# Hybrid attention layer on eight cores: second norm on VectorE, eight chunk buffers, later epilogue steps, slot 0's keys on VectorE

**Trace summary.** How to read it: one execution, slowest core, us unless ns; L and a number is a source line. 1 busy time by engine, 2 the same in 40 slices (tenths; PEclk the granted TensorE clock), 3 DMA queues, 4 the chain that set the end, 5 groups by cost and what they waited for, 6 DMA issues and landing times.

```text
span 2614.1 us, 56448 instructions; the slowest of 8 cores (2596.2 to 2614.1 us)
## 1 busy us (share of the span) xinstructions
PE 2387.2 (91%) x20428; PEld 1346.7 (52%) x20428; DVE 1297.3 (50%) x2634; ACT 1288.6 (49%) x1453; POOL 556.1 (21%) x440
## 2 busy tenths in 40 slices
PE   2678899999997999999999999999999999999896
PEld 1244455555554555555555555555555555555442
DVE  4276685574567335444444534454443344343564
ACT  1224556555564555555555556555555555554010
POOL 0021231232132120033005001400420050023054
PEclk9889999999999999999999999999999999999998
DMA  8955999899548535446444645555464555446342
GB/s 253 257 162 143 200 196 225 205 198 221 157 142 261 184 119 173 164 159 215 162 144 136 234 138 179 171 181 179 141 215 159 169 166 188 154 156 196 125 154 80
DMA packets 167493, 461.48 MB, mean 177 GB/s; under 512 B 17462, under 2 KB 38582, under 8 KB 147516
## 3 DMA queue, kind: packets, MB, share of 16 engines
q1 hardware_dynamic: 83708, 277.88, 32.1%
q10 hardware_dynamic: 73728, 135.30, 17.3%
q0 software_dynamic: 9792, 44.70, 8.7%
HBM read 431.07 MB, written 65.54 MB: 190 GB/s over the span
## 4 chain that ended last, share of the span: by engine, by line
PE 78%; DVE 10%; issue 5%; DMA 3%; ACT 2%; SPq 1%; POOL 1%; DVEq 0%; ACTq 0%; POOLq 0%
PE pst L862 22%; PE pst L741 18%; PE pst L873 11%; PE pst L722 10%; PE pst L843 3%; PE pst L793 3%; PE pst L821 2%; PE pst L800 2%; PE pst L807 2%; PE pst L814 2%; DMA R<-w_ada 1%; PE pst L850 1%; PE pst L713 1%; DVE dd L1130 1%; DVE R L1098 1%
## 5 line engine op out<-in xcount | busy, mean ns | idle before, releaser
L919 ACT ACTIVATE PT<-pst 128x1024 bf16<-128x1024 f32 x1088 | 1053.3, 1021 | 732.7 <-PE pst L722 731.5
L862 PE MATMUL pst<-R 128*128 128x512 bf16 x2816 | 657.4, 382 | 36.2 <-DVE R L1205 14.6
L741 PE MATMUL pst<-Vr,PT 128*128 128x129 bf16 x8448 | 583.9, 222 | 11.3 <-DVE Ocp L1117 7.8
L741 PEld LDWEIGHTS pst<-Vr,PT 128*128 128x128 bf16 x8448 | 489.5, 98 | 129.1 <-issue 128.9
L862 PEld LDWEIGHTS pst<-R 128*128 128x128 bf16 x2816 | 265.6, 98 | 319.4 <-issue 51.5
L722 PE MATMUL pst<-QT,Kr 64*128 64x256 bf16 x4352 | 340.4, 275 | 6.5 <-ACT PT L919 6.3
L873 PE MATMUL pst<-R 128*128 128x512 bf16 x1408 | 326.9, 381 | 8.0 <-DMA R<-wd_b 4.8
L722 PEld LDWEIGHTS pst<-QT,Kr 64*128 64x128 bf16 x4352 | 168.9, 95 | 225.8 <-issue 204.7
L1197 DVE SCALAR_TENSOR_TENSOR R<-R,pst 128x512 f32<-128x512 f32 x176 | 120.9, 687 | 325.5 <-ACT R L980 325.4
L1205 DVE SCALAR_TENSOR_TENSOR R<-R,pst 128x512 bf16<-128x512 f32 x176 | 120.9, 687 | 203.6 <-PE pst L862 202.6
L980 ACT ACTIVATE R<-pst 128x512 f32<-128x512 f32 x176 | 105.1, 597 | 215.2 <-PE pst L862 209.2
(11 more groups left out here) (114 smaller groups left out, 2089.7 us busy)
## 6 DMA issues: line engine op xcount, KB each, us to landing
Vr<-Vs ACTq DMA_DIRECT2D x256, 260.0 KB, 4.9
Kr<-KTs ACTq DMA_DIRECT2D x256, 256.0 KB, 4.3
R<-wg_b SPq DMA_DIRECT2D x40, 1024.0 KB, 7.2
R<-wu_b SPq DMA_DIRECT2D x40, 1024.0 KB, 6.9
R<-xT SPq DMA_DIRECT2D x128, 256.0 KB, 11.0
R<-wd_b SPq DMA_DIRECT2D x32, 1024.0 KB, 7.0
R<-w_ada SPq DMA_DIRECT2D x48, 512.0 KB, 10.2
R<-wo_b SPq DMA_DIRECT2D x16, 1024.0 KB, 6.7
```

The source lines that it names most:

```text
L741: ins = e.matmul(out=Oacc(m, tb), lhsT=PT[n % 2][:, pair, m, t, tb * 128:(tb + 1) * 128], rhs=Vr[r][:, (starts[pair] + t) % 8, 0:129], sta ...
L862: ins = e.matmul(out=bk, lhsT=tile_of(wk, j, fg)[:, kc, fl * 128:(fl + 1) * 128], rhs=hT2[:, kc, :], start=(kc == 0), stop=(kc == 7))
L919: e.activation(out=dst, in_=src, func=AF.Exp, scale=0.125).then_inc(p_rdy, 1)
```

**Old kernel.**

- times, 3 runs: 2614.66, 2798.05 (median), 2941.85 us
- profiled execution's own time, its span: 2615.8, 2614.1 us
- cores, shortest and longest: 2596.2 to 2614.1 us
- PE, DVE, ACT, POOL busy: 91%, 50%, 49%, 21%
- chain that ended last: PE 78%, DVE 10%, issue 5%, DMA 3%
- L1308 POOL (the gain in `ln2b`), mean of one: 2355 ns

**Reference program.**

```python
mod = silu(c) @ w_ada + b_ada                     # (B, 6D)
sh1, sc1, g1, sh2, sc2, g2 = jnp.split(mod, 6, axis=-1)
h = modulate(x, sh1, sc1)
q, k, v_a, z = jnp.split(h @ w_in, [512, 1024, 1536], axis=-1)
a = rms_norm(diff_attention(q, k, v_a, lam), subln_g) * 0.8     # causal, 4 heads x 2 maps
u, vs = jnp.split(gelu(z), 2, axis=-1)
g_out = spatial_gating(u, vs, sgu_ln_g, sgu_ln_b, w_spatial, b_spatial)
x = layer_norm(ALPHA * x + (1 + g1) * (concat(a, g_out) @ w_out), ln1_g, ln1_b)
h = modulate(x, sh2, sc2)
f = (silu(h @ w_gate) * (h @ w_up)) @ w_down
x = layer_norm(ALPHA * x + (1 + g2) * f, ln2_g, ln2_b)          # the second norm: ln2a, ln2b
```

**Patch.** The second norm's full-width passes go from one of VectorE and two of GpSimd to two of VectorE: (x - mean) * gain, in `ln2a`, and x * rstd + bias, in `ln2b`. The very last block is finished and stored in two halves. The first 16 chunks of `w_ada` go through eight buffers, the four old ones and the four of PT and QT, which are free until attention; all 16 loads are issued ahead of `w_in` and x. For runs of five or more batches, `ep2` goes from 3 to 5 and `fin` from 5 to 7 batches into the next run. Slot 0's keys of the own tile (t = 0) are copied from PSUM by VectorE, not by ScalarE. In slot 1's projections, the step `zn2` of slot 0's gating norm goes from the `v` steps of t = 1 to those of t = 0, which lie behind `att`.

```diff
@@ kvz
     for tb in range(4):
-        out += two("v", j, 1, tb) + zn2[tb:tb + 1] + ([("wc", 8 + tb)] if j == 0 and tb < 2 else [])
+        out += two("v", j, 1, tb) + (zn2[tb:tb + 1] if j > 1 else []) + ([("wc", 8 + tb)] if j == 0 and tb < 2 else [])
     out += [("vst", j, 1)]
     for tb in range(4):
-        out += two("v", j, 0, tb) + (x_steps(j + 1, 1, 2 * tb, 2 * tb + 2) if j + 1 < NSLOT else [])
+        out += two("v", j, 0, tb) + (zn2[tb:tb + 1] if j == 1 else []) + (x_steps(j + 1, 1, 2 * tb, 2 * tb + 2) if j + 1 < NSLOT else [])
@@ attention
-            at = {1: (1, 1, 1, 1, 2), 2: (1, 1, 1, 2, 3)}.get(length, (1, 1, 2, 3, 5))
+            at = {1: (1, 1, 1, 1, 2), 2: (1, 1, 1, 2, 3), 3: (1, 1, 2, 3, 5), 4: (1, 1, 2, 3, 5)}.get(length, (1, 1, 2, 5, 7))
@@ by_act
-    return key[0] in EVAC_ACT or (key[0] == "t" and key[2] % 2 == 1) or (key[0] == "k" and key[2] == 0)
+    return key[0] in EVAC_ACT or (key[0] == "t" and key[2] % 2 == 1) or (key[0] == "k" and key[1] > 0 and key[2] == 0)
@@ build_nc
+        wide = wch + [b[:, :, :, :, :].rearrange("p a m t n -> p (a m t n)").bitcast(F32) for b in PT]
+        wide += [b[:, :, :].rearrange("p h n -> p (h n)").bitcast(F32) for b in QT]
...
+        def chunk_buf(q):
+            if q < 16:
+                return q % 8, q // 8 + 1, q - 8
+            return q % 4, (q - 16) // 4 + 3, q - 4 if q >= 20 else q - 8
@@ sp_program
-                after(e, mod_used, q - 3)
-                e.dma_start(out=wch[q % 4], in_=w_ada[kc * 128:(kc + 1) * 128, PARTS[i] * 1024:PARTS[i] * 1024 + 1024]).then_inc(wch_ld[q % 4], 16)
+                b, _, old = chunk_buf(q)
+                after(e, mod_used, old + 1)
+                e.dma_start(out=wide[b], in_=w_ada[kc * 128:(kc + 1) * 128, PARTS[i] * 1024:PARTS[i] * 1024 + 1024]).then_inc(wch_ld[b], 16)
...
-            for q in range(4):
+            for q in range(8):
                 chunk_load(q)
...
-                    if q < 12 or 16 <= q < 44:
+                    if q < 8:
+                        chunk_load(q + 8)
+                    elif 16 <= q < 44:
                         chunk_load(q + 4)
-                    if q in (8, 10):
-                        wi_load((q - 8) // 2)
-                    if q == 11:
+                    if q == 7:
+                        wi_load(0)
+                        wi_load(1)
                         for kc in range(8):
                             x_load(0, kc)
                         wi_load(2)
...
+                    if (j, tb) == (NSLOT - 1, 3):
+                        for half in range(2):
+                            hs = slice(512 * half, 512 * half + 512)
+                            e.wait_ge(y_rdy, 4 * j + tb + 1 + half)
+                            e.dma_start(out=y[r0:r0 + 128, hs], in_=x1[j % 2][tb][:, hs]).then_inc(y_st[tb], 16)
+                        continue
@@ dve_program, ln1a and ln2a
                     e.tensor_scalar(out=sm[:, 14:15], in0=sm[:, 13:14], scalar1=LN_EPS, scalar2=None,
                                     op0=ALU.add).then_inc(ln2_var if which else ln1_var, 1)
+                    if which:
+                        seq.link(e.scalar_tensor_tensor(out=buf, in0=buf, scalar=sm[:, 12:13], in1=L2G, op0=ALU.subtract, op1=ALU.mult))
@@ dve_program, ln1b and ln2b
+                    if which:
+                        seq.settle(e)
+                        parts = 2 if (j, tb) == (NSLOT - 1, 3) else 1
+                        for part in range(parts):
+                            hs = slice(1024 // parts * part, 1024 // parts * (part + 1))
+                            e.scalar_tensor_tensor(out=buf[:, hs], in0=buf[:, hs], scalar=sm[:, 14:15], in1=L2B[:, hs], op0=ALU.mult,
+                                                   op1=ALU.add).then_inc(y_rdy, 1)
+                        continue
@@ pool_program
-                elif kind == "ln2b":
-                    j, tb = step[1:]
-                    buf = x1[j % 2][tb]
-                    e.wait_ge(yn_rdy, 4 * j + tb + 1)
-                    seq.link(e.tensor_tensor(out=buf, in0=buf, in1=L2G, op=ALU.mult))
-                    seq.settle(e)
-                    e.tensor_tensor(out=buf, in0=buf, in1=L2B, op=ALU.add).then_inc(y_rdy, 1)
```

More of the change, by code:

```diff
@@ L488, in build_nc @@
         lam_sum, lam_exp, lam_rdy, silu_c = sem("lam_sum"), sem("lam_exp"), sem("lam_rdy"), sem("silu_c")
-        wch_ld = [sem("wch_ld%d" % b) for b in range(4)]
+        wch_ld = [sem("wch_ld%d" % b) for b in range(8)]
         brow_ld, mod_used, mod_acc, fold_rdy = [sem("brow_ld%d" % i) for i in range(2)], sem("mod_used"), sem("mod_acc"), sem("fold_rdy")
@@ L506, in build_nc @@
         ln1_var, ln1_rs, xn_rdy, xp_rdy = sem("ln1_var"), sem("ln1_rs"), sem("xn_rdy"), sem("xp_rdy")
-        ln2_var, ln2_rs, yn_rdy, y_rdy = sem("ln2_var"), sem("ln2_rs"), sem("yn_rdy"), sem("y_rdy")
+        ln2_var, ln2_rs, y_rdy = sem("ln2_var"), sem("ln2_rs"), sem("y_rdy")
         y_st = [sem("y_st%d" % tb) for tb in range(4)]
@@ L678, in sp_program @@
                     j, tb = step[1], step[2]
+                    r0 = j * 512 + tb * 128
+                    if (j, tb) == (NSLOT - 1, 3):
[4 more added lines that the diff above has]
+                        continue
                     e.wait_ge(y_rdy, 4 * j + tb + 1)
-                    r0 = j * 512 + tb * 128
                     e.dma_start(out=y[r0:r0 + 128, :], in_=x1[j % 2][tb]).then_inc(y_st[tb], 16)
@@ L692, in sp_program @@
             for tb in range(4):
-                e.wait_ge(y_st[tb], 16 * NSLOT)
+                e.wait_ge(y_st[tb], 16 * NSLOT + (16 if tb == 3 else 0))
         def pe_program(e):
@@ L995, in dve_program @@
                     q = 8 * i + kc
-                    e.wait_ge(wch_ld[q % 4], 16 * (q // 4 + 1))
+                    b, turn, _ = chunk_buf(q)
+                    e.wait_ge(wch_ld[b], 16 * turn)
                     if kc == 0:
@@ L999, in dve_program @@
                             group_done(e, ("mf", i - 1, 1) if PARTS[i - 1] in (2, 5) else ("mt", i - 1))
-                        e.tensor_scalar(out=acc, in0=wch[q % 4], scalar1=cact[:, 0:1], scalar2=None, op0=ALU.mult).then_inc(mod_used, 1)
+                        e.tensor_scalar(out=acc, in0=wide[b], scalar1=cact[:, 0:1], scalar2=None, op0=ALU.mult).then_inc(mod_used, 1)
                     else:
                         e.wait_ge(mod_used, n_used)
-                        e.scalar_tensor_tensor(out=acc, in0=wch[q % 4], scalar=cact[:, kc:kc + 1], in1=acc,
+                        e.scalar_tensor_tensor(out=acc, in0=wide[b], scalar=cact[:, kc:kc + 1], in1=acc,
                                                op0=ALU.mult, op1=ALU.add).then_inc(mod_used, 1)
@@ L1185, in dve_program @@
                     e.tensor_scalar(out=buf, in0=buf, scalar1=sm[:, 14:15], scalar2=sm[:, 15:16], op0=ALU.mult,
-                                    op1=ALU.add).then_inc(yn_rdy if which else xn_rdy, 1)
+                                    op1=ALU.add).then_inc(xn_rdy, 1)
                 elif kind == "t" and step[2] % 2 == 0:
```

**Outcome.** Faster: a run takes 1.4% less time than it did.

| | before | after |
|---|---|---|
| undisturbed runs | 2614.66, 2617.74 us | 2582.0, 2582.9 us |
| ratio of the undisturbed runs | | 0.9863, 95% interval 0.9827 to 0.9899 |
| profiled execution's span | 2614.1 us (core 0) | 2580.4 us (core 6) |
| cores, shortest and longest | 2596.2 to 2614.1 us | 2564.8 to 2580.4 us |
| PE, DVE, ACT, POOL busy | 91%, 50%, 49%, 21% | 92%, 51%, 50%, 17% |

The kernel became 1.4% faster. (The medians of all four runs, 2707.89 and 2688.36 us, contain runs in which the cores of a die had a lower clock, and say little about the change.)

A forecast was written before the change was run, and what follows sets the result against it. TensorE is busy for 91% of the span, so only its idle time, at the start (paced by transfers) and the end, can be won. Sum: 2615 - 12 - 3 - 7 = 2593 us, range 2578 to 2608.

The forecast's parts named there:

- middle term: Middle: VectorE gains about 60 us of work, GpSimd loses about 150; the feed-forward matmuls' 14.6 us wait stays unchanged.
- The start: Start of the kernel, where transfers set the pace: fuller transfers and VectorE's copies of the keys save 12 us.
- the filled gap in the transfers: Start, 25 to 35 us: eight chunk buffers instead of four close a transfer gap of about 5 us.
- the keys' copies by VectorE: Start: value matmuls waited 19.4 us for ScalarE's key copies; with VectorE copying, 7 us of it is won.
- Slot 0's gating norm behind attention's start: Behind `att`: takes up to 5.6 us of waiting away, brings some back before the `s` steps; -2 us.
- `ep2` and `fin`: Placing these two steps later in the following run of batches: -1 us.
- The end: Behind the last matmul: VectorE, about 6.0 us per block, ends near 2603.7 us; the span ends about 7 us sooner.
- The way to the other side: Feed-forward woven with attention: added 1.3 us passes delay PSUM copies, stalling TensorE 1.5 us for 28 blocks; 2635 us.

**Why the prediction was right on the sign and missed the main cause.**

Measured: 2582 us against 2615, 1.4% faster (interval 1.0 to 1.7%). Forecast: 2593 us, 0.8%. The measured time lies in the stated range of 2578 to 2608 us, but the terms of the sum did not hold, and the largest effect stands in none of them.

**The main cause is one that the prediction had priced at zero.** It said that VectorE gains some 60 us of work and GpSimd loses 150 us that now and then stretched VectorE, and then took the feed-forward's wait for VectorE as unchanged. Averaged over the cores, the stretch in which attention is woven with the feed-forward became 28.9 us shorter, most of the whole gain. The cause is a collision of two engines. Before the change, two-operand operations of the attention epilogue on VectorE took 2.2 to 2.6 us beside a pass of GpSimd where they take 0.42 us alone: in that stretch 12 of 78 on every core before, none after. The copies out of PSUM, which free a bank for TensorE, stand behind them in VectorE's program order, and the feed-forward matmuls waited for these copies up to 4.8 us at a time. On one core these waits fell from 27.5 to 6.7 us between 1000 and 2400 us. With the second norm alone put back on GpSimd nearly all of the gain was gone (ratio to the kernel before 1.0000, interval 0.9954 to 1.0047; 28.3 of 33.8 us in the mean span), 16.0 us in this stretch and 8.1 us behind it. With the norm left on VectorE and two passes of GpSimd for each block that nobody reads, timed like the real ones, the gain was gone too (ratio 1.0016), with 23.4 us more in this stretch. So the presence of the passes at that moment costs by itself, without any hand-over of the norm's result. What is not accounted for: the norm and the later epilogue steps, put back one at a time, explain 20.5 of the 28.9 us, and the timed passes cost 7.4 us more than the norm did. The failed step is this middle term: the prediction set it at nothing and gave no reason, where the stretch became 28.9 us shorter. It named the stretched operations and gave them no price; the page of the profile showed GpSimd's passes with 2355 ns each, and what VectorE ran beside them was not looked at.

**The start, forecast -12 us.** It had counted 5 us for the filled gap in the transfers and 7 us for the keys' copies by VectorE. At the first `zu` matmul, the last of slot 0's projections, the change was 6.7 us ahead, and with four buffers put back all of it was lost (7.6 us). Kernels with the same start differ by 2.7 us there, so the gap was worth 5 to 8 us and the keys' copies nothing that shows: the 19.4 us of waiting that they took away at the value matmuls came back as one wait of 17.1 us at a later projection, `zv`, for the casts of `w_in`. The rule that the prediction itself stated, that `zv` and `zu` need the last pieces of `w_in` and these come no sooner than the bytes allow, should have made that term zero.

**Slot 0's gating norm behind attention's start, forecast -2 us.** It took 4.1 us of waiting away (5.65 to 1.53) and added one of 14.1 us, for a net loss of about 8 us; with the step put back the kernel took 2571.8 to 2576.3 us in place of 2582, and its mean span was 4.5 us shorter, although it was already 2.4 us behind ahead of this step. The prediction had named a payment behind it without adding it up: VectorE reaches the fourth block only after x modulation and an epilogue, and GpSimd's two passes come behind that.

**`ep2` and `fin`, forecast -1 us.** Put back early, the mean span grew by 5.5 us, of which 4.5 lie in the feed-forward stretch, where VectorE again waited for GpSimd's small power operation. The later place also raised a wait for the first norm, where the feed-forward begins, from 1.4 to 6.3 us.

**The end, forecast -7 us.** Right, and for the stated reason: the time behind the last matmul fell from 20.6 to 13.1 us, and with the norm alone put back it was 20.6 again. VectorE took 6.0 us for a block there and ended 10.1 us behind the last matmul, both as forecast.

**The way to the other side** (the added passes of VectorE stall the feed-forward matmuls) did not come. VectorE's 1.28 us passes were added in that stretch and the waits of the matmuls still fell, from 14.6 to 1.6 us for one copy and from 13.9 to 6.2 us for the other.

The forecast's total came near only because errors of both signs met: a gain of 29 us in the feed-forward stretch was left out but for 1 us, the start was counted 4 us or more too high, and a loss of about 8 us was booked as a gain of 2.

**What to carry to other kernels.**

Before a job is given to GpSimd because VectorE is busy, look at what VectorE runs beside its wide passes: compare one operation's duration alone and beside a pass, and find the copy that TensorE needs behind it. When a wait is removed, find the next thing that the waiting work needs, and when that arrives; if it comes from a saturated transfer queue, the wait only moves. And when a step moves from before a barrier to behind it, count its whole chain over all engines against the first reader, since here 4.1 us were bought for 14.1.

**What the runs showed of the hardware that was not expected.**

A two-input SBUF operation of VectorE beside GpSimd's 2.35 us passes does not slow down in proportion to its size: 0.42 us became 2.2 to 2.6 (128x256), 0.69 became 1.99 (128x512). Three such operations in a row, between 1174.92 and 1182.13 us on core 0 of the kernel before, each ended 0.3 us behind the end of the pass that they met. Operations that read one operand from PSUM stayed at 0.67 to 0.69 us, in 519 cases inside a pass, and the norm statistics with one input at 0.69. The Trainium skill (SBUF — State Buffer, "Who interferes with whom") gives both as rules, and adds that an instruction in a two-port mode contends with GpSimd as well, and that `tensor_scalar` can enter such a mode. The trace agrees: the 128x1024 scale and shift of the kernel before (L1185) took 0.81 us alone, and 2.65 us when it began at 2601.56 us beside a pass that ran from 2601.30 to 2603.66.

The clock adds to each such wait. In the kernel with timed idle passes, TensorE idled 4.8 us and then ran eight 128x512 matmuls in 3.57 us where they take 1.89 us. Stretches of its core 0 (length, PE, PEld, DVE, ACT, POOL busy, PEclk, DMA share, GB/s):

```profile
1160.00:1171.00 11.00, 10.88 (x100) 6.18 (x100) 10.12 (x10) 6.34 (x8) 9.42 (x5) 1.00 0.69 200
1171.00:1175.90 4.90, 0.11 (x2) 0.03 (x2) 4.69 (x5) 0.85 (x2) 3.20 (x2) 0.87 0.24 90
1175.90:1179.50 3.60, 3.60 (x10) 1.11 (x12) 0.97 (x3) 0.00 (x0) 3.00 (x2) 0.50 0.00 0
1179.50:1183.00 3.50, 3.45 (x29) 2.37 (x30) 0.69 (x1) 1.94 (x2) 3.36 (x3) 0.72 0.31 82
```

The granted clock fell from 2.4 to 1.2 GHz: it was 1.00 before the wait, 0.87 over the wait, 0.50 behind it and 0.72 in the stretch after that. So a wait of 4.8 us cost at least 1.7 us more behind it.
